# Interleaving the feature-major projections with the norm and token-major tiles, one 512-column block at a time

**Profile.** How to read it: one execution, slowest core, us unless ns; L and a number is a source line. 1 busy time by engine, 2 the same in 40 slices (tenths; PEclk the granted TensorE clock), 3 DMA queues, 4 the chain that set the end, 5 groups by cost and what they waited for, 6 DMA issues and landing times. The chain is left out here.

```text
span 8564.4 us, 86805 instructions; the slowest of 8 cores (8525.1 to 8564.4 us)
## 1 busy us (share of the span) xinstructions
PE 4876.8 (57%) x26111; PEld 2360.3 (28%) x26111; DVE 2801.6 (33%) x4599; ACT 1938.7 (23%) x3009; POOL 852.0 (10%) x1044
## 2 busy tenths in 40 slices
PE   5588665433222254999958865543322225499991
PEld 1243233221111121444434333322111112144440
DVE  0231244443455312222223124344345531222222
ACT  1121233223222111112122123322322211111110
POOL 0250021000000011000034011100000001100000
PEclk8899755555555576999989975555555558799995
DMA  7544322331111453111144332232111146311115
GB/s 253 163 139 98 105 54 56 64 62 44 47 43 45 133 164 113 56 56 43 42 133 133 97 102 57 58 59 61 48 45 46 40 136 176 102 53 57 50 35 177
DMA packets 596228, 737.78 MB, mean 86 GB/s; under 512 B 376894, under 2 KB 445624, under 8 KB 582200
## 3 DMA queue, kind: packets, MB, share of 16 engines
q1 hardware_dynamic: 137852, 335.92, 12.8%
q10 hardware_dynamic: 348512, 191.79, 8.8%
q0 software_dynamic: 109408, 204.52, 8.5%
HBM read 540.15 MB, written 232.83 MB: 90 GB/s over the span
## 5 line engine op out<-in xcount | busy, mean ns | idle before, releaser
L160 PE MATMUL pp<-hT,wfm 128*128 128x512 bf16 x2944 | 669.0, 385 | 106.0 <-ACT stgf L155 41.2
L160 PE MATMUL pg<-h2T,wgu 128*128 128x512 bf16 x2816 | 670.1, 381 | 8.3 <-DVE h2T L148 8.3
L160 PE MATMUL pu<-h2T,wgu 128*128 128x512 bf16 x2816 | 666.9, 380 | 0.0
L160 PE MATMUL ps_s<-qT,kTp 64*128 64x128 bf16 x2304 | 456.1, 339 | 331.7 <-DMA kTp<-akT 331.7
L160 PE MATMUL pd<-wdr,actT 128*128 128x512 bf16 x2816 | 610.4, 379 | 0.0
L139 ACT ACTIVATE pT<-ps_s 128x512 bf16<-128x512 f32 x576 | 342.6, 597 | 734.4 <-PE ps_s L160 728.4
L142 DVE TENSOR_TENSOR actT<-wds,pu 128x512 bf16<-128x512 f32 x352 | 242.0, 688 | 801.0 <-PE pu L160 783.3
L160 PE MATMUL pso<-wo,mx 128*128 128x512 bf16 x1024 | 249.7, 404 | 358.5 <-DMA xo<-xb 141.2
L160 PE MATMUL ps_o<-pT,Vr 128*128 128x128 bf16 x2304 | 341.9, 303 | 187.2 <-POOL pT L142 112.3
L160 PEld LDWEIGHTS pp<-hT,wfm 128*128 128x128 bf16 x2944 | 282.1, 99 | 492.5 <-issue 185.4
L913 DVE TENSOR_TENSOR_SCAN Sst<-Adec,big 128x128 bf16<-128x128 f32 x512 | 373.7, 730 | 79.6 <-issue 18.4
(11 more groups left out here) (166 smaller groups left out, 5986.2 us busy)
## 6 DMA issues: line engine op xcount, KB each, us to landing
xa<-xo POOLq DMA_DIRECT2D x64, 512.0 KB, 5.0
xf<-xa SPq DMA_DIRECT2D x64, 512.0 KB, 3.2
xr<-xa ACTq DMA_DIRECT2D x64, 512.0 KB, 4.0
xb<-xr POOLq DMA_DIRECT2D x64, 512.0 KB, 4.9
wada<-w_ada SPq DMA_DIRECT2D x12, 2048.0 KB, 10.1
wada<-w_ada ACTq DMA_DIRECT2D x12, 2048.0 KB, 8.9
wgu<-w_gate_up POOLq DMA_DIRECT2D x16, 1408.0 KB, 11.2
Vr<-vaug ACTq DMA_DIRECT2D x192, 96.0 KB, 2.1
```

The lines of the kernel that those rows point to most:

```text
L160: self.op(PE, lambda e: e.matmul(out, lhsT=lhsT, rhs=rhs, start=start, stop=stop), reads, writes, inc=inc)
```

**Starting point.**

| | value |
|---|---|
| time before, median | 8641.6 us |
| profiled execution, its own time | 8565.9 us |
| its span, slowest core | 8564.4 us |
| TensorE busy over the span | 4876.8 us (57%) |
| VectorE / ScalarE / GpSimd busy | 2801.6 / 1938.7 / 852.0 us |
| layer 0, first token-major matmul / first feature-major matmul | 318.4 / 579.1 us |
| 450 to 500 us (norm and token-major): TensorE busy, clock, DMA share | 39.37 of 50 us, 1.00, 0.54 |
| 600 to 650 us (feature-major, bf16): TensorE busy, matmuls, clock | 50.00 of 50 us, 233, 1.00 |
| 800 to 850 us (feature-major, f32): TensorE busy, matmuls, clock, DMA share | 42.11 of 50 us, 179, 0.97, 0.44 |
| wfm load, issue to landing, median | 5.1 us |

**Reference program.**

```python
D_MODEL, SEQ, DEPTH, BATCH = 1024, 4096, 2, 8
IN_SPLITS = (384,) * 3 + (384,) * 4 + (256,) * 5
def hybrid_mixer(h, w_in, w_out, ret_gn, hgrn_gn, lb):
    proj = h @ w_in
    cuts = [int(i) for i in np.cumsum(IN_SPLITS)[:-1]]
    aq, ak, av, rq, rk, rv, rg, hq, hzf, hzb, hi, hg = jnp.split(proj, cuts, axis=-1)
    ...
    return mixed @ w_out
def reference(x, c, w_ada, b_ada, g_mix, w_in, ...):
    cond = jax.nn.silu(c)
    for layer in range(DEPTH):
        mod = (cond @ w_ada[layer] + b_ada[layer]).reshape(B, N_MOD, 1, D)
        ...
        h = rms_norm(x, g_mix[layer]) * (1.0 + scale1) + shift1
        y = hybrid_mixer(h, w_in[layer], w_out[layer], ...)
        x = x + (gate1 * y).astype(x.dtype)
        h = rms_norm(x, g_ffn[layer]) * (1.0 + scale2) + shift2
        x = x + (gate2 * swiglu(h, w_gate_up[layer], w_down[layer])).astype(x.dtype)
    return rms_norm(x, g_final)
```

**Patch.** In the projection phase the 23 weight tiles get a buffer each and are all loaded at the start. The feature-major loop is turned inside out: block by block, and within a block over the 23 groups. Norm tiles 0 to 3 and their token-major tiles run first; those of block tb + 1 are placed inside block tb, a norm tile after groups 1, 6, 11 and 16, a token-major tile after groups 4, 9, 14 and 19. In the first phase all `w_ada` loads go through SyncE's queue.

```diff
@@ first phase
-                    P.ld(SP if it % 2 == 0 else ACT, w[:],
+                    P.ld(SP, w[:],
                          w_ada[L, :, n * 512:(n + 1) * 512].rearrange("(kc kp) n -> kp kc n", kp=128),
                          (), [f"wada{it % 3}"])
@@ projection phase
-                wfm = [P.sb(ph, f"wfm{i}", [128, 8, 128], BF16) for i in range(3)]
+                wfm = [P.sb(ph, f"wfm{i}", [128, 8, 128], BF16) for i in range(23)]
...
-                norm_tile(0)
-                norm_tile(1)
-                for t in range(NT):
-                    if t + 2 < NT:
-                        norm_tile(t + 2)
-                    tm_tile(t)
                 fm = []
...
                 for ci, (c0, dst, j, scl, dt_) in enumerate(fm):
-                    wi = ci % 3
-                    w = wfm[wi]
-                    P.ld(POOL, w[:], w_in[L, :, c0:c0 + 128].rearrange("(kc kp) n -> kp kc n", kp=128), (), [f"wfm{wi}"])
-                    for tb in range(8):
+                    P.ld(POOL, wfm[ci][:], w_in[L, :, c0:c0 + 128].rearrange("(kc kp) n -> kp kc n", kp=128), (), [f"wfm{ci}"])
+
+                def fm_blk(tb, hook):
+                    for ci, (c0, dst, j, scl, dt_) in enumerate(fm):
+                        w = wfm[ci]
                         pi = ppi()
                         p_ = pp[pi]
                         for k in range(8):
                             P.mm(p_[:], w[:, k, :], hT[:, k, tb * 512:(tb + 1) * 512], k == 0, k == 7,
-                                 [f"wfm{wi}"] + [("hT", tb * 4 + q) for q in range(4)], [f"pp{pi}"], inc=(k == 7))
+                                 [f"wfm{ci}"] + [("hT", tb * 4 + q) for q in range(4)], [f"pp{pi}"], inc=(k == 7))
...
-                        P.ld(SP, dst[j * 128:(j + 1) * 128, tb * 512:(tb + 1) * 512], st_[:], [ks], [("fm", ci)])
+                        P.ld(SP, dst[j * 128:(j + 1) * 128, tb * 512:(tb + 1) * 512], st_[:], [ks], [("fm", ci, tb)])
+                        hook(ci)
+
+                for q in range(4):
+                    norm_tile(q)
+                for q in range(4):
+                    tm_tile(q)
+                for tb in range(8):
+                    def hook(ci, tb=tb):
+                        if tb + 1 < 8:
+                            if ci in (1, 6, 11, 16):
+                                norm_tile(4 * (tb + 1) + (ci - 1) // 5)
+                            if ci in (4, 9, 14, 19):
+                                tm_tile(4 * (tb + 1) + (ci - 4) // 5)
+                    fm_blk(tb, hook)
                 P.barrier()
```

**Estimate beforehand.** It took the projection phase as bound by TensorE and its waits: -93 + 168 + 35 + 28 = +138 us a layer, +276 us for two, less 15 us, gives 8900 us; overlap and a milder start make it 8860 us (8730 to 9010).

**Outcome.** Run time went up by 3.4%.

The changed kernel takes 8912.1 us (median of 11 runs) against 8600.6 us (median of 10 runs of the kernel before, measured beside it): ratio 1.0341, 95% interval 1.0292 to 1.039. It is slower.

The account below looks back on a forecast made before the run.

Parts of the forecast that it names:

- four terms a layer: Projection phase, per layer: -93 us removed waits, +168 us norm-tile stalls, +35 us start, +28 us clock, together +138 us.
- overlap and a milder start: Landings and evictions that overlap, and a milder start, were said to make 8860 us likeliest instead of 8900 us.
- Stalls at the norm tiles: Each of 28 norm tiles stalls TensorE for eviction, DMA issues, landing and xn pass: about 6 us, 168 us a layer.
- Clock after the gaps: Slower matmuls after each of 28 new gaps, up to 2 us each; half was counted, 28 us a layer.
- What interleaving removes: TensorE waits in token-major and feature-major stretches vanish: about 36 us and 57 us, 93 us a layer.
- The start: 23 weight loads in GpSimd's queue ahead of the first token-major stores lengthen a blockage by 30 to 40 us.
- The first phase: Before the projection, ScalarE's loads no longer wait for its 32 squares; this may give back 15 us.
- The strongest way to the other side: Clock stays up, start free, stalls about 5 us: +47 us a layer, about 8710 us; within 2%, chance 0.32.

**Why the prediction was right.**

The main cause of the slowdown is that each interleaved norm tile loads its x immediately before it needs it. SyncE issues that load only after the store of the feature-major group just computed, which waits for the eviction of that group, and TensorE, in program order, waits for all of it. Over the 28 interleaved tiles of layer 0 TensorE stood for 195 us, and the clock, which fell to 0.50 in the gaps looked at, cost about 62 us more. With nothing changed but the load issued one norm tile ahead, the projection phase of layer 0 fell from 890 to 677 us and that of layer 1 from 874 to 670 us, and the kernel went from a ratio of 1.0341 to 0.9784 (interval 0.9648 to 0.9921).

The prediction of 8860 us (8730 to 9010) added four terms a layer, +138 us in sum, took off 15 us for the first phase, which gives 8900 us, and then another 40 us for overlap and a milder start. Layer 0 shows:

- Stalls at the norm tiles: forecast 28 x 6 = 168 us, measured 194.8 us. The chain was right: eviction, issue of the store and of the load, landing, xn pass (VectorE's scaling of the tile). The landing was 4.5 us instead of 3.8 us, and issues and hand-overs were a little longer.
- Clock after the gaps: forecast 28 us, measured about 62 us. The 28 tiles and 184 groups took 724.8 us; without gaps they need 184 x 1.72 + 28 x 5.4 = 467.7 us (4.94 us for a tile's matmuls and 0.45 us for a norm tile's transposes), and 724.8 - 467.7 - 194.8 = 62.3 us, or 2.2 us a gap. Read tile by tile against the kernel with the load ahead it is 2.1 us: the transposes take 0.80 us instead of 0.45 us until the next matmul, the three groups behind them 7.0 us instead of 5.2 us. The mechanism was named and a price of about 2 us was known; counting half of it, for which no row spoke, was the mistake. The kernel before had shown the price after a single gap (a token-major tile in 7.28 instead of 4.94 us), and gaps that come back every 22 to 28 us pay it each time.
- What interleaving removes: forecast 93 us, measured 575.0 - 467.7 = 107.3 us. All of it is there: in the stretch of the 28 tiles TensorE no longer waits for staging buffers. That this is because the f32 stores now come mixed with other work was not tested. (The forecast's 2.03 us a group is the mean of the whole feature-major stretch, 579 to 953 us, and not of the row it names, which gives 2.2 us for the f32 half.)
- The start: forecast +35 us, measured +31.5 us. The forecast laid it on GpSimd's queue, which does block: the third token-major tile's eviction waits for a store that stands behind 16 pad stores (of zeros) and 23 weight loads (issued from 330 to 369 us). But with the weight loads moved behind the first four token-major tiles only 12 us came back in layer 0 and none in layer 1, because the first groups then waited 22 and 20 us for the weights themselves. So the size was right, and the place in the queue was not all of the cause.
- Not foreseen: the end of the phase, -17 us. Before, the last stores were a backlog: SyncE still issued 11 of them after the last matmul, over 23 us, and the barrier fell 26 us after it; after, it issued two and the barrier fell 8 us after the last matmul.
- The first phase: forecast -15 us, measured -22.7 us between the traces. With this edit alone in the kernel before the ratio was 0.9971 (interval 0.9892 to 1.005), so its worth for the whole kernel was not told apart from nothing.

So too small a sum for gaps and clock (+61 us) was set off in part by what came back in the removed waits, the start and the end (-35 us), 27 us too little for layer 0 and 18 us for layer 1. The 40 us taken off at the end for overlap and a milder start are hardly found in the traces: the stalls came out at 7.0 us instead of 6 us, and the start was milder by 3.5 us a layer. The change forecast was 8860 - 8642 = 218 us, or 2.5%; the measured 3.4% is 293 us. That the time itself came within 52 us (8912 against 8860) is partly luck: the kernel before measured 8600.6 us over ten executions, 41 us under the 8641.6 us of two from which the forecast started. The strongest way to the other side, a clock that stays up with stalls of 5 us and a free start (its terms give 8720 us, not the 8710 us stated), failed on all three points.

**What to carry to other kernels.**

When a load moves together with its consumer into another loop, look at what stands in front of it in its issue queue: a load placed behind a store inherits the wait for the result that is stored, and its own landing time is then bare. Interleaving two streams of matmuls paid here (48 us a layer, with the start still blocked) once the inputs of the inserted part were issued one insertion ahead, and cost 165 and 156 us without that. And a gap of about 7 us on TensorE that comes back with every step costs more than its length, since the clock falls in it; gaps of 0.9 to 1.7 us did not.

**What the runs showed of the hardware.**

- In a gap of 6.6 us the granted clock was 1.00 for the first stretch, 0.73 in the stretch from 1.6 to 3.6 us after the last matmul, and 0.50 then until about 3 us after the restart. In the next gap, of 6.5 us, it was still 1.00 from 1.7 to 3.7 us after the last matmul and 0.70 in the 2 us after that, so the fall doesn't come at one fixed distance. In the kernel before, after a gap of 3.65 us, the transposes still took 0.61 us, but the clock was 0.57 and 0.58 in the 4 us of matmuls behind them. In gaps of 0.9 to 1.7 us it stayed at 1.00.
- SyncE alone feeding 2 MB loads moved no less than SyncE and ScalarE in turn: 269 GB/s over the first 250 us against 260 GB/s, and TensorE was busy 183.9 us of them against 150.4 us (with this edit alone 269 GB/s and 187.4 us). In the kernel before ScalarE issued the first of its w_ada loads only at 87.6 us, behind its work on the squares of x. The Trainium skill says in "DMA: Bandwidth & Descriptors", section "Issuing engines are not separate DMA queues", that issuing from several engines only saves issue time. The figures agree so far that the second issuing engine moved no more; with ScalarE's loads held back they are no clean test of it.
- The 23 weight loads (f32 in memory, bf16 in SBUF) took 15.3 us each to land (median) with up to eight under way, against 5.1 us in the kernel before, which never had more than three; from 341.9 to 368.1 us GpSimd issued 14 of them, one every 2.0 us.
